# A four-layer decoder trunk on eight cores: loads, recurrences and norms of its first step rearranged

### Which function is being tuned?

```python
proj = xn @ w_in                                   # 1024 -> [u | v | gate | xb], 512 each
u = gelu(proj_u);  v = rmsnorm(gelu(proj_v), v_norm)
a_out = u * (tril(W_s) v + b)                      # inside chunks of 128 positions
xc = conv_b + sum(xb[t+k-3] * conv_w[k] for k in range(4))
r, i = sigmoid(xc @ wa + ba), sigmoid(xc @ wx + bx)    # 8 heads of 64
log_a = -8 * r * softplus(-lam);  a = exp(log_a)
h[t] = a[t] * h[t-1] + sqrt(-expm1(2*log_a)) * (i * xc)
y = concat([a_out, h * gelu(gate)]) @ w_out
x = x + y
x = x + square(relu(rmsnorm(x) @ w1)) @ w2         # 1024 -> 4096 -> 1024
```

### What was edited?

1. **Loads.** The ten vector loads are issued by ACT. SP issues x of tile 0 first, tile 1 when tile 0 has landed, tile 2 right behind it in two halves of 1 MB with staging of their own (`XS2`: `CAT` and the upper half of `XN`), tile 3 in `HT` when tile 1 has been transposed. On TensorE tiles 1 and 2 are transposed ahead of V of tile 0, tile 3 behind it (`XPL`). The second weight block waits for tile 2, the third for the second, the fourth for tile 3 (`rings`).
2. **Recurrences.** In tiles 0 and 1 of layer 0, blocks j = 2, 3 have buffers of their own (`T1` in `HT`, `XCB1` in `RT`), and all four go through each phase together (`lru_bufs`, `lru_at`, `lru_after`). In other tiles the second pair's place moves from 5.0 to 5.05.
3. **Norms.** For the same two tiles, the squares of odd blocks go to POOL (`squares_by`, `squares`), in both the mixer's and the MLP's norm. The roots of the MLP's norm are kept in `XNT` (`RSF0`), not in `T`, and wait for tile 0's gate projection and no longer for the last block of `CAT` of tile 1; `MLPN` has new places.
4. **Places.** `PACE` has new rows for steps 0 and 1 and for steps 4 and 5, with small ones for 2, 3, 6 and 7.

```diff
-    (0, 1): [4.95, 5.25, 6.4, 7.7, 9.4, 9.6, 10.65, 11.95, 12.65],
-    (1, 0): [0.1, 0.4, 1.4, 1.6, 1.8, 3.95, 4.7, 5.0, 6.35],
+    (0, 1): [2.8, 4.5, 6.2, 6.95, 8.0, 8.8, 10.1, 11.8, 12.45],
+    (1, 0): [0.0, 0.4, 1.2, 1.6, 1.65, 4.65, 5.6, 5.7, 6.95],
...
+XPL = [-9, 1.6, 1.7, 2.5]
...
+        XS2 = [R.bitcast(F32).rearrange("p (c n) -> p c n", c=2) for R in (CATR[:, :], XNR[:, 4096:8192])]
+        T1 = [HTR[:, 1024 * i:1024 * (i + 1)].bitcast(F32) for i in range(8)]
+        XCB1 = [RT[i][:, 0:256].bitcast(BF16) for i in range(2)]
...
-        RSF = TR[:, 0:1040]
+        RSF, RSF0 = TR[:, 0:1040], XNTR[:, 0:2080].bitcast(F32)
...
+        def squares_by(kind, l, t, c):
+            return kSq if l == 0 and t < 2 and c % 2 else aSq
...
+        def lru_bufs(l, t, j):
+            B, C = (T1, XCB1) if l == 0 and t < 2 and j >= 2 else (T, XCB)
+            return B[j % 2], B[2 + j % 2], B[4 + j % 2], B[6 + j % 2], C[j % 2]
+
+        def lru_at(l, t, j, what):
+            i = ("conv", "copy", "gate", "tanh", "gx", "exp", "ln", "root", "b", "scan", "carry").index(what)
+            if l == 0 and t < 2:
+                return 4.2 + 0.01 * j + (0.2 * (j // 2) if i < 5 else 0) + (
+                    0, 0.2, 0.38, 0.42, 0.5, 0.9, 1.0, 1.1, 1.2, 1.24, 1.3)[i]
+            return (4.2 if j < 2 else 5.05) + 0.01 * (j % 2) + (
+                0, 0.2, 0.38, 0.42, 0.5, 0.52, 0.57, 0.62, 0.7, 0.74, 0.79)[i]
+
+        def lru_after(l, t, j):
+            if l == 0 and t < 2:
+                return (0, 0, j) if t else None
+            return (l, t, j - 2) if j >= 2 else None
...
             def rings():
-                    elif n == 1:
-                        at = 1.02
+                    elif n:
+                        at = (1.02, 2.6, 3.6)[n - 1]
...
                     elif n == 1:
-                        pool.wait_ge(dX[1], 1)
+                        pool.wait_ge(dX[3], 1)
+                    elif n == 3:
+                        pool.wait_ge(dX[1], 3)
+                    elif n == 2:
+                        pool.wait_ge(dRing[slot_of[("u", 0, 0)]], ("u", 0, 0))
...
+            def squares(kind, t):
+                for c in range(8):
+                    if squares_by(kind, 0, t, c) is kSq:
+                        yield norm_place(kind, 0, t, norm_step(kind) * c)
+                        x_ready(pool, kind, 0, t, c)
+                        sq_free(pool, kind, 0, t, c)
+                        x = X[:, c, t * 512:(t + 1) * 512]
+                        handle.tensor_tensor(SQ[:, c % 4, :], x, x, ALU.mult).then_inc(*kSq.up((kind, 0, t, c)))
...
             def load_x():
-                    yield (-12, -11.5, 0.5, 1.5)[t]
+                    yield (-13, -11.5, -11.4, 0.5)[t]
                     if t == 1:
-                        sp.wait_ge(dRing[slot_of[("v", 0, 0)]], ("v", 0, 0))
-                    elif t:
-                        sp.wait_ge(mTr, ("x", t - 1, 7))
+                        sp.wait_ge(dX[0], 0)
+                    if t == 2:
+                        for h in range(2):
+                            if h:
+                                sp.wait_ge(mTr, ("x", 0, 7))
+                            handle.dma_start(out=XS2[h], in_=I["x_p"][1024 + 256 * h:1280 + 256 * h, :].rearrange(
+                                "(tb p) d -> p tb d", p=128)).then_inc(*dX[3].up(h))
+                        continue
+                    if t == 3:
+                        sp.wait_ge(mTr, ("x", 1, 7))
```

More of the change, by code:

```diff
@@ L207, in build @@
             "dVecs", "dWr", "dSgu", "dOld", "dWbd", "dPw", "dSpt", "dSgv")]
-        dX = [sem(f"dX{i}", 16) for i in range(3)]
+        dX = [sem(f"dX{i}", 16) for i in range(4)]
         dSt = [sem(f"dSt{i}", 16) for i in range(2)]
@@ L545, in even @@
                 for j in range(4):
-                    yield place(l, t, lru(j) + 0.38 + 0.005 * (j % 2))
+                    yield place(l, t, lru_at(l, t, j, "gate"))
                     pe.wait_ge(dWbd, (l, 3))
@@ L709, in act_program, with vector_loads @@
             f = handle.activation
+            def vector_loads():
+                yield -12.5
+                srcs = [
+                    (T[0], I["norm_mix"].rearrange("l (c p) -> (l c) p", p=128), 0, 32),
+                    (T[0], I["norm_ffn"].rearrange("l (c p) -> (l c) p", p=128), 32, 32),
+                    (T[0], I["norm_final"].rearrange("(c p) -> c p", p=128), 64, 8),
+                    (T[0], I["conv_w"].rearrange("e k (c p) -> (e k c) p", p=128), 72, 32),
+                    (T[0], I["conv_b"].rearrange("e (c p) -> (e c) p", p=128), 104, 8),
+                    (T[0], I["gate_a_b"].rearrange("e (c p) -> (e c) p", p=128), 112, 8),
+                    (T[0], I["gate_x_b"].rearrange("e (c p) -> (e c) p", p=128), 120, 8),
+                    (T[1], I["lru_lambda"].rearrange("e (c p) -> (e c) p", p=128), 0, 8),
+                    (T[1], I["pool_b"].rearrange("o (c p) -> (o c) p", p=128), 8, 16),
+                    (T[1], I["pool_scale"].rearrange("o (c p) -> (o c) p", p=128), 24, 16),
+                ]
+                for i, (dst, src, r0, n) in enumerate(srcs):
+                    handle.dma_start(out=dst[r0:r0 + n, 0:128], in_=src).then_inc(*dVecs.up(i))
             def vectors():
@@ L750, in norm @@
                     g = 0 if t < 2 else 1
-                    if l % 2 == 0:
+                    if l == 0 and t < 2:
+                        act.wait_ge(mG, (0, 0, 3))
+                    elif l % 2 == 0:
                         act.wait_ge(vCat, (l, HALVES[g][1], 7))
@@ L841, in even @@
                       AF.Copy).then_inc(*aXb.up((l, 4, 0)))
-                for j0 in (0, 2):
-                    for step in range(5):
-                        for j in (j0, j0 + 1):
+                together = l == 0 and t < 2
+                order = [(step, j) for js in ((0, 1), (2, 3)) for step in range(5) for j in js]
+                if together:
+                    order = [(step, j) for js in ((0, 1), (2, 3)) for step in (0, 1) for j in js] + [
+                        (step, j) for step in (2, 3, 4) for j in range(4)]
+                for step, j in order:
                             p = j % 2
-                            thr, thi, a_ = T[2 + p], T[4 + p], T[6 + p]
+                            xc, thr, thi, a_, xcb = lru_bufs(l, t, j)
+                            after = lru_after(l, t, j)
                             dvec = [DV[:, o + e_ * 4 + j:o + e_ * 4 + j + 1] for o in (DHBA0, DHBX0, DHC0, DC0)]
-                            yield place(l, t, lru(j) + (0.2, 0.42, 0.52, 0.57, 0.62)[step] + 0.01 * p)
+                            yield place(l, t, lru_at(l, t, j, ("copy", "tanh", "exp", "ln", "root")[step]))
                             if step == 0:
                                 act.wait_ge(vConv, (l, t, j, 3))
-                                if j >= 2:
-                                    act.wait_ge(mGate, (l, t, j - 2, 1))
+                                if after:
+                                    act.wait_ge(mGate, (*after, 1))
+                                elif together:
+                                    act.wait_ge(mTr, ("st", 0, 3))
                                 elif t:
@@ L1147, in cat_free @@
             def cat_free(l, t):
-                if (l, t) == (0, 1):
-                    dve.wait_ge(mTr, ("x", 0, 7))
+                if l == 0 and t < 2:
+                    dve.wait_ge(mTr, ("x", 2, 7))
                 elif t:
@@ L1180, in lru_part @@
                 stt(thi, thi, 0.5, a2, op0=ALU.mult, op1=ALU.mult).then_inc(*vGx.up((l, t, j, 1)))
-                yield place(l, t, c + 0.74)
+                yield place(l, t, lru_at(l, t, j, "scan"))
                 dve.wait_ge(vGx, (l, t, j, 1))
@@ L1454, in h_free @@
             else:
-                eng.wait_ge(mTr, ("x", 3, 7))
+                for j in (2, 3):
+                    eng.wait_ge(vScan, (0, 1, j, 1))
         def pool_program(handle):
@@ L1604, in pool_program @@
             parts = [constants(), rings(), prepare(0, 1.1), prepare(2, 16 * 3 + 10)]
+            parts += [squares(kind, t) for kind in ("mix", "mlp") for t in range(2)]
             for s in range(9):
```

114 lines of the change are left out of this document (59 added, 55 removed), and 16 rows, old and new, of the table PACE.

### Where does the old version spend its time?

The page is one execution under the profiler, slowest core; times in us unless marked ns, Lnnn a source line. Parts: engine busy times, 40 slices in busy tenths (PEclk is TensorE's granted clock), DMA queues, the critical chain, the costliest instruction groups (busy, mean ns, idle before and its releaser), DMA issues.

```text
span 2523.3 us, 40984 instructions; the slowest of 8 cores (2511.9 to 2523.3 us)
## 1 busy us (share of the span) xinstructions
PE 2377.5 (94%) x13426; PEld 1279.9 (51%) x13426; DVE 1247.1 (49%) x1957; ACT 897.8 (36%) x1633; POOL 730.3 (29%) x967
## 2 busy tenths in 40 slices
PE   5667999899999998999999999989999999999997
...
GB/s 156 149 101 60 91 86 86 80 120 90 68 68 68 76 75 56 68 81 71 103 99 84 83 86 92 94 80 104 76 68 71 73 75 67 65 72 101 101 51 68
DMA packets 200910, 212.24 MB, mean 84 GB/s; under 512 B 7848, under 2 KB 193360, under 8 KB 200676
## 3 DMA queue, kind: packets, MB, share of 16 engines
q0 software_dynamic: 187296, 185.87, 48.9%
q1 hardware_dynamic: 13412, 23.76, 3.3%
...
HBM read 386.56 MB, written 10.89 MB: 158 GB/s over the span
## 4 chain that ended last, share of the span: by engine, by line
PE 85%; DVE 5%; issue 4%; ACT 3%; DMA 2%; POOL 0%; SPq 0%; DVEq 0%; ACTq 0%; POOLq 0%
PE ps L655 66%; PE ps L586 4%; PE ps L449 2%; PE ps L567 2%; PE ps L534 2%; PE ps L509 2%; PE ps L486 2%; DVE TR L1315 1%; DMA HT<-x_p 1%; PE ps L475 1%; PE ps L609 1%; PE ps L551 1%; DVE TR L1172 1%; PE ps L420 1%; DMA ring<-w_in 1%
## 5 line engine op out<-in xcount | busy, mean ns | idle before, releaser
L655 PE MATMUL ps<-XN,ring 128*128 128x512 bf16 (+2 forms) x5120 | 944.7, 340 | 9.2 <-DVE XN L1074 7.4
L655 PE MATMUL ps<-HT,ring 128*128 128x512 bf16 (+3 forms) x5120 | 929.8, 341 | 7.4 <-POOL HT L1602 5.2
L655 PEld LDWEIGHTS ps<-XN,ring 128*128 128x128 bf16 x5120 | 501.0, 98 | 417.7 <-issue 23.2
L655 PEld LDWEIGHTS ps<-HT,ring 128*128 128x128 bf16 x5120 | 496.8, 98 | 415.2 <-issue 23.0
L1602 POOL TENSOR_TENSOR HT<-RT 128x512 bf16<-128x512 f32 (+2 forms) x480 | 458.0, 958 | 402.2 <-ACT RT L944 396.0
L944 ACT ACTIVATE RT<-ps 128x347 f32<-128x347 f32 (+2 forms) x640 | 325.2, 512 | 666.4 <-PE ps L655 633.9
L1388 DVE TENSOR_TENSOR X<-X,ps 128x512 f32<-128x512 f32 (+3 forms) x640 | 368.2, 582 | 286.2 <-PE ps L655 280.5
L1501 POOL DMA_DIRECT2D ring<-ffn_w x128 | 116.1, 907 | 662.4 <-PE ps L655 511.6
L1395 DVE TENSOR_TENSOR HT<-RT 128x512 bf16<-128x512 f32 (+2 forms) x160 | 101.3, 633 | 413.6 <-ACT RT L944 412.8
L745 ACT ACTIVATE SQ<-X 128x512 bf16<-128x512 f32 x288 | 169.7, 621 | 94.2 <-PE ps L449 62.0
L1315 DVE TENSOR_TENSOR TR<-TR 128x526 f32<-128x526 f32 (+3 forms) x160 | 140.7, 879 | 13.2 <-DVE TR L1300 3.5
(11 more groups left out here) (207 smaller groups left out, 1609.0 us busy)
## 6 DMA issues: line engine op xcount, KB each, us to landing
ring<-ffn_w POOLq DMA_DIRECT2D x128, 1024.0 KB, 8.4
ring<-w_in POOLq DMA_DIRECT2D x32, 1024.0 KB, 9.6
ring<-w_out POOLq DMA_DIRECT2D x16, 1024.0 KB, 9.9
...
HT<-x_p SPq DMA_DIRECT2D x3, 2048.0 KB, 15.5
XN<-x_p SPq DMA_DIRECT2D x1, 2048.0 KB, 10.2
...
```

The lines of the kernel that those rows point to most:

```text
L655: mm = handle.matmul(PS[b][:, 0:N], W[:, k, mi * 128:(mi + 1) * 128], rhs, start=(k == 0), stop=(k == 7))
```

### How long did it take before?

| | |
|---|---|
| median of 3 runs | 2525.58 us |
| profiled execution | 2525.42 us |
| its span, slowest core | 2523.3 us (the others 2511.9 to 2517.1) |
| TensorE busy, share of the span | 2377.5 us, 94% |
| DVE, ACT, POOL busy | 1247.1, 897.8, 730.3 us |
| granted TensorE clock, mean of the core | 0.967 of full speed |

### What did the forecast say?

It took TensorE to bound the last 2294.5 us, and chains and loads step 0. From 2525.4 it took 0.6 (A), 19 (B), 6.5 (C) and 11 (D): 2488 us, range 2468 to 2508.

### Did it help?

Faster: a run takes 1.6% less time than it did.

Six runs of the changed kernel have a median of **2482.31 us** (2479.51 to 2630.88); six of the kernel before, taken beside them, have 2525.51. The ratio is 0.9836, 95% interval 0.9817 to 0.9855: 1.6% less, some 41 us. The profiled execution took 2489.46, of it 2487.0 the span of core 6. The forecast was 2488, range 2468 to 2508.

A forecast was written before the change was run, and what follows sets the result against it.

The forecast's parts named there:

- A: Loads, from the start to tile 0's x projection: ends at 75.5 instead of 76.1, -0.6; bounds 70 and 89.
- the 85 at which I wanted A called wrong: Sign set beforehand: if tile 0's x projection starts at 85 us or later, A was wrong.
- B: Tile 0's x projection to tile 1's: 57 us instead of 76, -19; bounds +53 and +65.
- C: Tile 1's x projection to the first MLP group that runs through: -6.5; bounds -10 and 0.
- The price of the squares: Term of C: GpSimd's squares end later than ACT's, exposing 0.4 us, the last one's surplus.
- the rule of the lock: Trainium skill: GpSimd and DVE lock their shared port pair; 16 squares could cost DVE up to 12, sum 2500.
- came near 12: Sign for C: wrong if TensorE still waits over 12 us between the gates of tile 1.
- D: After the first free MLP group: new places shorten gate waits and raise the clock, -11; bounds 0 and -28.
- the 10 to be given back: Term of D: 10 us of new waits opened by the moved gates and by V 11 us earlier in step 4.
- rival 1: Loads cost more: both blocks take 25, x starts at 89, +13.5 on A; 2502 us, chance 0.15.
- rival 3: More gain: queues share evenly (A -4), B at its lower bound (-4), D at -22; 2469 us, chance 0.17.
- Rivals 2, 4 and 5: 2: D gives nothing, 2499, chance 0.2; 4: gates slower, 2540 to 2582, 0.04; 5: pairs still in sequence, 2512, 0.02.

The follow-up runs named there:

- e9: The changed kernel, with SP waiting for tile 1's last gate projection before it issues the four copies of old state; 2471.3 us.
- e7: The changed kernel, with the recurrence pairs of tiles 0 and 1 of step 0 in the same buffers, one after the other; 2503.2 to 2506.0 us.
- e5: The changed kernel, with all squares of step 0's norms on ACT and none on GpSimd; 2472.4 us.
- e8: The kernel before, with the new place tables and MLP norms of steps 1 to 5 and the second pair at 5.05; 2499.9 and 2500.1 us.

### Why the prediction came out, point by point

- **A, -0.6 forecast, +7.1 on core 6 (+10.3 in the median).** It missed. The order of events was as forecast, each some 3 late (on core 6 tile 1 landed at 34.9 for 32, tile 2 at 42.1 for 39; V ran from 46.6 to 54.2 for 45 to 52). Against the forecast's 75.5, core 6 reached 83.2 by these terms: the block of u was issued 3.0 late (42.6 for 39.6), behind tile 2; it took 26.2 for 24; u began 0.3 behind it and took 14.1 for 10; and the 1.9 that I had added for the block of x was not needed, as it landed under u, at 78.0. So two steps failed: the landing of tile 2, and the size of u. For u I had priced matmuls, evictions and small matmuls, but no clock. Its first eight matmuls took 3.57 behind the wait of 8.15 and its other groups 2.27, at a granted clock of 0.74 from the start of u to its end. In e9, where it follows tile 3's transposes with no wait for the block, the groups take 1.9 and u takes 10.9 on the same core:

```profile
62.01 1.89 PE L552 MATMUL ps<-XNT,ring 128*128 128x512 bf16 x8
72.94 1.89 PE L577 MATMUL ps<-XNT,ring 128*128 128x512 bf16 x8
```

The price of the block beside tile 3 and the copies was near, 24 for a median of 24.8. What the sum did not see is that the copies could be moved out of it: without them A is 73.5 (e9). 83.2 is under the 85 at which I wanted A called wrong; core 7, at 85.3, is over it.
- **B, -19 forecast, -16.7 (-18.8).** Right, with its steps: second gates at +17.3, V's next group at +37.2 where I had the first gelu's end at +36.1, x of tile 1 at +59.3 (+57.1 in the median, +57 forecast). e7 puts 13.2 on the buffers and the common phases.
- **C, -6.5 forecast, +2.8 (-1.8).** The mechanism was right: the output projection of tile 0 ended at +32.1 (+31.4 forecast). The price of the squares, 0.4, is the term that failed. They held the product ahead of the first result, which came at +45.6 instead of +42.2, and then the norm. e5 gives 7.3 for them in C and 1.8 in B; with them gone C is 9.1 under before, so the rest of the term gave 2.2 more than its 6.9. I had the rule of the lock before me, spread it over 16 squares and took it for a bound of the whole; its cost came at two products that TensorE waits for. On core 6 the low clock came on top: its first MLP matmul is 68.5 behind x of tile 1, that of the cores 0 to 5 61.5 to 64.5. No wait between the gates of tile 1 came near 12.
- **D, -11 forecast, -29.5 (-29.8), beyond my bound of -28.** Three of its terms were mis-sized, and one was not there. The gates lost 11.7 of their 22.6, where I had 15. The clock gave 9.2, where I had 6. And the 10 to be given back were not: the other waits fell by 8.6 instead. I had read the moved places as a trade between engines; and e8 shows that 10.1 us hung on the second pair's shift of 0.05, which stands in the change and had no term in the sum.
- **The sum** was 2 under the profiled execution and 6 over the median because A's and C's excess (7.7 and 9.3) stood against D's 18.5. That is luck: three of four terms were off by more than 7, and the range held because their errors cancelled. Half of rival 1 (loads cost more: 7.7 of its 13.5 on A) and D's part of rival 3 (29.5, beyond its 22) came true together; the even sharing of rival 3 did not. Rivals 2, 4 and 5 did not occur: D was not zero, no new wait of 3.4 took a gate's place, and the pairs did run together.

What stays open: why the other queue's extra 2.1 MB took 9.9 us beside the block, 4.7 per MB for the 3.5 of the forecast; whether the 2.9 of D that e8 lacks are the new step 0, the pair of gates in step 4 or no effect at all; and why cores 6 and 7 had the lower clock. None was tried further.
